# Issuing the reads of XT and X (transposed and straight inverses) from GpSimd's queue instead of SyncE's, in an eight-core hybrid RWKV-7 / attention block

## The diff under test

The functions `diagonals`, `transposed_in` and `straight_in` move from the SyncE program of stage 2 to GpSimd's, with their waits. SyncE keeps `picture`, `blocks_in`, `inverses_out` and all weights, in the order they had. On GpSimd the first two XT stand ahead of the x_last additions, the first two X behind them, and then come, for each further pair of blocks, two XT and two X.

```diff
@@ stage2_sync
-            def diagonals(t, m, start, signal):
-
-                sp.wait_ge(s_img2, 16 * (t // 2) + 16)
-                for j in range(2):
-                    at_ = start + (t % 2) * 64 * IMG2 + j * (SUB * 2 * P + SUB)
-                    sp.dma_start(m[t % 2][rows(j), :, :], bass.AP(d_i.tensor, at_, [[2 * P, SUB], [8 * IMG2, H], [1, SUB]])
-                                 ).then_inc(signal[t % 2], 16)
-
-            def transposed_in(t):
-
-                if t >= 2:
-                    B.result(sp, ("Q", t - 2))
-                diagonals(t, XT, 0, s_xt)
-
-            def straight_in(t):
-
-                if t >= 2:
-                    B.result(sp, ("G", t - 2))
-                else:
-                    sp.wait_ge(s_kt, 2 * NP)
-                diagonals(t, X, P, s_xl)
-
...
             inverses_out(0)
-            for t in range(2):
-                transposed_in(t)
-            for t in range(2):
-                straight_in(t)
             load_own(sp, 0)
             load_own(sp, 1)
             for j in range(2, len(own_raw)):
                 load_own(sp, j)
             inverses_out(1)
-            transposed_in(2)
-            transposed_in(3)
             picture(4)
             picture(5)
             blocks_in(2)
-            straight_in(2)
             for t in range(LAST):
...
                 if t % 2 and (t + 3) // 2 < NT // 2:
                     inverses_out((t + 3) // 2)
-                    transposed_in(t + 3)
-                    transposed_in(t + 4)
-                if t + 3 < NT:
-                    straight_in(t + 3)
@@ stage2_gpsimd
+            def diagonals(t, m, start, signal):
+
+                pool.wait_ge(s_img2, 16 * (t // 2) + 16)
+                for j in range(2):
+                    at_ = start + (t % 2) * 64 * IMG2 + j * (SUB * 2 * P + SUB)
+                    pool.dma_start(m[t % 2][rows(j), :, :], bass.AP(d_i.tensor, at_, [[2 * P, SUB], [8 * IMG2, H], [1, SUB]])
+                                 ).then_inc(signal[t % 2], 16)
+
+            def transposed_in(t):
+
+                if t >= 2:
+                    B.result(pool, ("Q", t - 2))
+                diagonals(t, XT, 0, s_xt)
+
+            def straight_in(t):
+
+                if t >= 2:
+                    B.result(pool, ("G", t - 2))
+                else:
+                    pool.wait_ge(s_kt, 2 * NP)
+                diagonals(t, X, P, s_xl)
+
+            for t in range(2):
+                transposed_in(t)
             projected(pool, NPRE - 1)
             last = slice(WIN - BAND, WIN)
             for k in range(0, KD, 2):
                 two = slice(k, k + 2)
                 pool.tensor_tensor(xown[:, two, last], hhi[:, QUART - 1, two, last].bitcast(F32),
                                    hlo[:, QUART - 1, two, last].bitcast(F32), ALU.add).then_inc(s_xown, 1)
+            for t in range(2):
+                straight_in(t)
+            for t in range(2, NT, 2):
+                for u in (t, t + 1):
+                    transposed_in(u)
+                for u in (t, t + 1):
+                    straight_in(u)
             pool.wait_ge(s_var, 1)
```

## The computation

```python
def rwkv7_time_mix(p, mu, w0, w_up, a0, a_up, g_up, k_k, k_a, r_k, gn_g, gn_b):
    ...
    def step(S, inp):
        r_t, w_t, k_t, v_t, kk_t, a_t = inp
        sa = jnp.einsum('bhvk,bhk->bhv', S, -kk_t)
        S = (S * w_t[:, :, None, :]
             + sa[..., None] * (kk_t * a_t)[:, :, None, :]
             + v_t[..., None] * k_t[:, :, None, :])
        return S, jnp.einsum('bhvk,bhk->bhv', S, r_t)
    ...
    _, o = lax.scan(step, S0, xs)
    ...

def reference(x, norm_mix_g, w_in, ...):
    h = rmsnorm(x, norm_mix_g[l])
    proj = h @ w_in[l]
    p_rwkv, q, k_att, v_att = jnp.split(proj, ...)
    o_rwkv = rwkv7_time_mix(p_rwkv, ...)
    o_attn = swa_sink_attention(q, k_att, v_att, sinks[l])
    mix = jnp.concatenate([o_rwkv, o_attn], axis=-1)
    x = x + mix @ w_out[l]
    h = rmsnorm(x, norm_ffn_g[l])
    gate, up = jnp.split(h @ w_gate_up[l], 2, axis=-1)
    x = x + (jax.nn.silu(gate) * up) @ w_down[l]
    return rmsnorm(x, norm_final_g)
```

## Baseline

| | us |
|---|---|
| time, median of 3 runs | 443.19 (441.51 to 443.35) |
| the profiled execution, its own time | 444.3 |
| its span on the slowest core (core 5) | 442.4 |
| spans of the eight cores | 430.8 to 442.4 |
| PE busy (share of the span) | 395.7 (89%) |
| DVE busy | 266.4 (60%) |
| ACT busy | 199.8 (45%) |
| POOL busy | 102.3 (23%) |
| the hardware queue's packets, share of 16 engines | 50.8% |

### Its profile

The page is one execution under the profiler, slowest core; times in us unless marked ns, Lnnn a source line. Parts: engine busy times, 40 slices in busy tenths (PEclk is TensorE's granted clock), DMA queues, the critical chain, the costliest instruction groups (busy, mean ns, idle before and its releaser), DMA issues.

```text
span 442.4 us, 9801 instructions; the slowest of 8 cores (430.8 to 442.4 us)
## 1 busy us (share of the span) xinstructions
PE 395.7 (89%) x4234; PEld 320.3 (72%) x4234; DVE 266.4 (60%) x402; ACT 199.8 (45%) x276; POOL 102.3 (23%) x39
## 2 busy tenths in 40 slices
PE   2799999989898679987979898889698999999993
PEld 1588756878677569977969787876346888888882
DVE  3793665997589385494359365720545756676552
ACT  3872676985232122113211214531736577765611
POOL 1000000000002040000000000000491888988860
PEclk9899999997999989998999999999799888888898
DMA  7972001001150597593632455543609999999501
GB/s 195 327 269 95 1 2 47 10 39 47 43 103 12 69 227 153 107 245 114 119 86 62 81 162 168 168 181 135 237 9 320 311 339 349 330 346 343 219 1 48
DMA packets 62827, 67.67 MB, mean 153 GB/s; under 512 B 52032, under 2 KB 52416, under 8 KB 61376
## 3 DMA queue, kind: packets, MB, share of 16 engines
q1 hardware_dynamic: 62784, 67.04, 50.8%
HBM read 61.15 MB, written 5.78 MB: 151 GB/s over the span
## 4 chain that ended last, share of the span: by engine, by line
PE 59%; DVE 14%; DMA 12%; ACT 4%; issue 4%; SPq 3%; POOL 2%; POOLq 0%; DVEq 0%; ACTq 0%
PE bank L1884 23%; PE bank L328 14%; PE bank L1092 6%; DMA inv_scratch<-LM 6%; PE bank L1069 2%; DMA xin<-in_x_t 2%; POOL f_lo L895 2%; PE bank L340 2%; ACT f_hi L887 2%; DMA LA<-n_scratch 2%; DMA n_scratch<-N 1%; PE bank L1178 1%; PE bank L1189 1%; DVE LM L1001 1%; PE bank L1274 1%
## 5 line engine op out<-in xcount | busy, mean ns | idle before, releaser
L895 POOL TENSOR_TENSOR f_lo<-f_raw,f_hi 128x1024 fp32r<-128x1024 f32 (+2 forms) x17 | 88.2, 5188 | 18.7 <-ACT f_hi L887 18.5
L328 PE MATMUL bank<-hhi,w_hi 128*128 128x512 f32 x144 | 62.4, 433 | 11.3 <-DVE hlo L687 11.3
L895 DVE TENSOR_TENSOR f_lo<-f_raw,f_hi 128x3072 fp32r<-128x3072 f32 (+2 forms) x17 | 54.4, 3202 | 29.4 <-ACT f_hi L887 29.2
L887 ACT ACTIVATE f_hi<-f_raw 128x4096 fp32r<-128x4096 f32 (+1 forms) x17 | 59.7, 3524 | 17.6 <-DMA f_raw<-in_w_gu 9.7
L328 PE MATMUL bank<-hhi,w_lo 128*128 128x512 f32 x144 | 58.4, 406 | 0.0
L328 PE MATMUL bank<-hlo,w_hi 128*128 128x512 f32 x144 | 58.3, 405 | 0.0
L328 PEld LDWEIGHTS bank<-hhi,w_hi 128*128 128x128 f32 x144 | 28.4, 198 | 23.3 <-DVE hlo L687 11.8
L1884 PE MATMUL bank<-f_hi,h2hi 128*128 128x512 f32 x88 | 38.7, 440 | 1.8 <-DVE h2lo L2022 1.7
L1884 PE MATMUL bank<-f_hi,h2lo 128*128 128x512 f32 x88 | 37.7, 428 | 0.0
L1884 PE MATMUL bank<-f_lo,h2hi 128*128 128x512 f32 x88 | 37.6, 428 | 0.0
L1558 POOL TENSOR_SCALAR sm<-sm 128x8 f32<-128x8 f32 x1 | 0.2, 198 | 151.3 <-DVE sm L1867 151.3
(11 more groups left out here) (226 smaller groups left out, 749.3 us busy)
## 6 DMA issues: line engine op xcount, KB each, us to landing
f_raw<-in_w_gu SPq DMA_DIRECT2D x11, 2048.0 KB, 14.4
f_raw<-in_w_down SPq DMA_DIRECT2D x5, 2048.0 KB, 12.7
w_own<-in_w_in SPq DMA_DIRECT2D x11, 512.0 KB, 7.7
xin<-in_x_t SPq DMA_DIRECT2D x8, 512.0 KB, 12.8
wo<-in_w_out SPq DMA_DIRECT2D x8, 512.0 KB, 5.6
w_raw<-in_w_in SPq DMA_DIRECT2D x7, 512.0 KB, 3.9
inv_scratch<-zeros SPq DMA_DIRECT2D x4, 512.0 KB, 12.8
n_scratch<-N SPq DMA_DIRECT2D x16, 128.0 KB, 2.5
```

The source lines that it names most:

```text
L328: mm = pe.matmul(o, w[s][:, k, :], x[:, q, k, :], start=k == 0 and n == 0, stop=k == KD - 1 and n == 2)
L887: act.activation(fhi[f % len(fhi)][:, 0:n], fraw[i][:, 0:n], ACT.Copy).then_inc(s_fhi, 1)
L895: eng.tensor_tensor(flo[i][:, c], fraw[i][:, c], fhi[f % len(fhi)][:, c].bitcast(F32), ALU.subtract).then_inc(signal, 1)
```

## Measured

New time over old: 1.0094, so slower.

| | before | after |
|---|---|---|
| time, median of 21 runs, us | 443.68 | 449.08 |
| ratio to before, with its 95% interval | | 1.0094 [1.0067, 1.0121] |
| profiled execution, its own time, us | 444.3 | 446.34 |
| its span on the slowest core, us | 442.4 (core 5) | 444.5 (core 6) |
| spans of the eight cores, us | 430.8 to 442.4 | 425.4 to 444.5 |

The changed kernel is slower by 0.94%, some 4.2 us. In some executions of either kernel the cores of one die show a lower granted clock and take longer; the ratios in this document leave these out and the medians do not, so 449.08 / 443.68 is more than 1.0094.

The account below looks back on a forecast made before the run. TensorE was taken as bounding between 150 and 262 us, with short waits on reads. Losses of 2.8 + 2.4 + 1.4 less 2.8 gained made +3.8 us on 443.19: 447.0 us predicted, range 441.0 to 455.0.

Parts of the forecast that it names:

- the first term: Third coupling: XT there at 185.6 us, where the coupling began at 182.81, so 2.8 us lost.
- all three losses: Third, seventh and fifth couplings: 2.8, 2.4 and 1.4 us lost to later reads of XT.
- Each GpSimd issue takes 1.8 us: Transfers moved to GpSimd: likeliest issue cost estimated at 1.8 us, near three times SyncE's 0.65, for 512 pieces of 256 B.
- two XT issues take 2.4 us more at the seventh coupling: Coupling at 252.42 us: two XT issues through GpSimd take 2.4 us more, all on the path.
- The other way that the prediction named: GpSimd issues as fast as SyncE, nothing lost, 2.8 us gained: 440.4 us; faster by over 0.5% got 0.17.
- The first two X behind the x_last additions cost 2.8 us at the third coupling: X after additions ending at 162.7 us delays the second inverse write to 178.2 instead of 175.03: 2.8 us lost.
- 1.4 us lost at the fifth coupling: XT issued from 214.07 us would land near 218.3, coupling starts at 219.29: 1.4 of the same 2.4 us show.
- At most 2.8 us gained, what VectorE idled for LA: SyncE freed of issues ahead of the next picture: LA comes earlier, gain capped by VectorE's 2.82 us idle.

## Review

### Why the prediction was right in its outcome, and where its sum was wrong

The prediction said 447.0 us, 3.8 us slower than before: 2.8 us lost at the third coupling, 2.4 at the seventh and 1.4 at the fifth, 2.8 gained on VectorE's last LA. (A coupling is TensorE's first step on a block; it needs the block's XT.) The ratio of 1.0094 on 443.7 us is 4.2 us. The total and the sign came out, by luck: the greatest loss was not among the terms by its cause, the first term did not show, and all three losses were priced from an issue cost that isn't there.

**The main cause.** SyncE issues transfers in one fixed order. Before the change the reads of XT and X for the last pair of blocks waited there for the inverses to be written to DRAM, and that held back four output-projection weight loads, 2 MB, behind them. The change took the reads out, so nothing held the weights: on core 6 the first load was issued 0.4 us behind the write, 5 us ahead of the first XT, and the other three within 0.5 us of it. The DMA engines were then busy 0.96 to 1.03 of the time at 245 to 285 GB/s on that core. On the eight cores XT landed 6.6 to 9.9 us after its issue instead of 3.0 to 4.7, and TensorE idled 5.2 to 8.6 us for it at the seventh coupling instead of 1.3 to 2.7: 5.0 us of mean loss between the sixth and the seventh. With those weights held until XT had landed, the same kernel, all reads still on GpSimd, took 440.2 us against 443.23 of before, ratio 0.9883 [0.9806, 0.9959]: the whole loss went, and a gain showed. With the weights moved ahead of the reads in the kernel before, without any GpSimd transfer, the two executions that can be compared took 448.6 and 450.9 us, and the idle time was 7.0 to 8.7 us. With the last pair's XT put back on SyncE ahead of the weights, all other reads on GpSimd, the ratio to before was 0.9967 [0.9926, 1.0007]. The Trainium skill, "DMA: Bandwidth & Descriptors", section "Issuing engines are not separate DMA queues", says that transfers of all issuing engines run on the same 16 DMA engines and interleave; the trace agrees, by the 8.72 us that one XT took amid the weights and the 3.03 us without them.

**"Each GpSimd issue takes 1.8 us" was wrong, by far.** It took 0.68 us, SyncE's 0.61 (medians). It was an estimate from the 512 pieces of each transfer, and no row had borne it out. From it came the step "two XT issues take 2.4 us more at the seventh coupling". The loss there was 5.0 us, and the issue cost had next to no part in it: with the weights held, GpSimd's two issues and a landing of 3.0 to 3.5 us left the coupling idle 1.7 to 2.4 us, as SyncE's had. So the 2.4 us stood where a true loss was, for a false reason. The other way that the prediction named, a GpSimd that issues as fast as SyncE and a gain of 2.8 us, had its condition met within 0.07 us an issue, and the kernel lost time all the same: neither way counted the weights.

**"The first two X behind the x_last additions cost 2.8 us at the third coupling" was wrong.** The second write of the inverses did go out later, at 173.97 us on core 6, near the 173.7 of the prediction, but by other terms: the four issues took 2.7 us instead of 7.2, and X landed 5.8 to 6.7 us after its issue instead of 3.81. The write itself was priced at 4.50 us, the time of the last one. In the profile of before this second write had taken 14.13 us on core 5 (from 160.89), behind SyncE's six loads of w_own (3 MB). After the change, XT was issued at 180.41 us on core 6 instead of 171.65, and the third coupling still waited for it on two cores of eight only, 0.6 and 1.6 us: there had been room. With the first X issued ahead of the additions the time was no lower: ratio 1.0127 [1.008, 1.0175] to before, against 1.0094.

**A smaller loss stood in no term.** SyncE no longer issues the first pair's reads between the first write and w_own, so w_own goes out at once (147.93 us on core 6; 153.35 before). From the issue of the second LA read (144.91 us there) to the first coupling it took 14.2 and 14.8 us in the mean of the cores in two profiles of before, and 14.5 and 14.6 in the two changed versions that kept these reads on SyncE; it took 15.6 with the change, and 16.1 to 17.1 in the three other kernels with these reads on GpSimd. By the third coupling 0.6 to 0.9 us of it is left. That the early w_own is the cause is likely by the same mechanism, but no run held it back.

**"1.4 us lost at the fifth coupling" had the place right and the size too high.** It waited for XT on three cores of eight, 0.3 to 3.7 us, 0.9 us in the mean of all (0.1 before), and the mean stretch from the fourth to the fifth coupling was 18.0 us before and after. With the weights held it waited on seven cores, and that stretch took 19.0 us, so some loss is there; the issue cost that it was priced from explains 0.1 us.

**"At most 2.8 us gained, what VectorE idled for LA" had the mechanism right; its size stays open.** SyncE, freed of six issues, sent the last picture (the N matrices of the last blocks) earlier, and VectorE no longer waited for the LA made of it. But the 2.8 us were read on one core; on the eight they were 2.7 to 4.5, and behind VectorE stood TensorE. Core 6 of the kernel before, TensorE's timeline, then windows (length, busy time of PE, PEld, DVE, ACT and POOL, granted clock, DMA share, GB/s):

```profile
224.76 0.51 PE L1178 MATMUL bank<-S,kkn 64*64 64x64 f32 x10 [3.62 <-DVE S L1707]
```

```profile
220.00:224.00 4.00, 1.14 (x9) 0.95 (x8) 1.44 (x5) 0.00 (x0) 0.00 (x0) 1.00 0.74 130
224.00:228.00 4.00, 2.94 (x53) 2.75 (x54) 3.50 (x14) 1.25 (x3) 0.00 (x0) 0.74 0.16 55
228.00:232.00 4.00, 4.00 (x54) 3.66 (x54) 1.01 (x3) 0.00 (x0) 0.00 (x0) 0.50 0.31 70
```

Behind the wait TensorE's granted clock was 0.50 for some 6 us on this core, and on core 7 too. The stretch from the fifth to the sixth coupling shrank by 4.6 us in the mean. That is the trace's figure; in time, the kernel before with the three reads of this place alone moved to GpSimd had a ratio of 1.0002 [0.9943, 1.0062], which neither shows a gain nor allows more than 2.5 us of it. That moving all reads can gain is shown by the kernel with the weights held (1.2% faster than before, 0.4 to 1.9% by its interval); which of the moved reads bring it is not settled.

**What the sum also left out: the clock after a wait.** On the four cores where the seventh coupling waited 7.56 us or more, the way from it to the first feed-forward matmul took 77.1 to 77.6 us; on the four with 5.2 to 6.0 us it took 74.7 to 75.9. That alone shows little, as in the first profile of before, with waits of 1.3 to 2.7 us, it took 73.2 to 77.1 us; the mean over the cores went from 75.5 to 76.3. On core 6 the granted clock was 0.50 (1.2 GHz) from 254 to 262 us, the first 4 us of work after the wait among them, and the coupling's matmuls took 1.86 us instead of 1.09. How much of the loss that is stays open: it is read from one profile, and no run changed the clock alone. The Trainium skill, "TensorE: Matmul & The Clock Gate", Part 1, has it that an idle TensorE falls back to 1.2 GHz and that work releases it; the trace agrees, with 0.50 granted during the wait and 0.96 in 262 to 266 us.

**Why the two profiles differ by 2.1 us only.** The first profile of before had a granted clock of 0.82 to 0.85 in the feed-forward part, the changed kernel 1.00. A second profile of before had 1.00, so the profile of before was long for a reason that isn't the kernel's. The slowest core began the feed-forward part at 329.6 and 332.4 us in the two profiles of before and at 335.2 us in that of after; over all cores the mean moved by 1.8 us (325.5 to 327.3). The time is that of the slowest core, and the changed kernel's cores spread over 19.1 us (425.4 to 444.5), those of before over 11.6 us in the first profile (430.8 to 442.4) and 16.5 in the second (424.7 to 441.2). Whether that spread belongs to the kernel is open.

### To carry to other kernels

A queue that waits in order is also a gate for all that stands behind its waits. Before moving waiting transfers to another queue, list what is then free to go, with its bytes, and ask which urgent small read it will meet; bulk loads that nobody needs soon can be held by a wait on the small read's landing. Read the waits on every core before a term is taken from one, and take no issue cost for a queue whose rows the profile hasn't got: bound it, and let the range carry it.

### What the runs showed of the hardware

- A GpSimd issue of 512 pieces of 256 B took 0.68 us, SyncE's 0.61 (medians), and with the weight loads held a read landed as soon (3.0 to 3.5 us against SyncE's 3.0 to 4.7 before the change).
- The 4.2 MB through GpSimd's queue are counted as 1,536 packets, 48 a transfer; through SyncE's queue the same transfers were 62,784 - 45,888 = 16,896 packets, 528 each.
- XT queued behind 2 MB on SyncE's own queue (6.7 to 9.0 us to landing) and XT on another queue, issued amid the same four loads (6.6 to 9.9 us), fared alike.
- The same 256 KB write of the inverses took, in the kernel before, 4.5 to 4.8 us with no bulk load right ahead of it and 11.4 to 14.1 us behind six 512 KB loads of w_own.
